# One decoder layer on one core: the sums and the inverse root of the second norm moved between engines, and the chunk inputs loaded in two halves

**Trace summary.** How to read it: one execution, slowest core, us unless ns; L and a number is a source line. 1 busy time by engine, 2 the same in 40 slices (tenths; PEclk the granted TensorE clock), 3 DMA queues, 4 the chain that set the end, 5 groups by cost and what they waited for, 6 DMA issues and landing times.

```text
span 1361.8 us, 28414 instructions
## 1 busy us (share of the span) xinstructions
PE 1310.3 (96%) x11178; PEld 1248.8 (92%) x11178; DVE 841.9 (62%) x1400; ACT 559.3 (41%) x814; POOL 380.0 (28%) x499
## 2 busy tenths in 40 slices
PE   6999999999999998998999999999989999999996
PEld 5999999999998797986999888789989999999996
DVE  4355545565556467997987542155878558755864
ACT  4424122222224343326877543234645224423444
POOL 4124334457991530202657522200000000000000
PEclk9999999999999899999999999999999999999998
DMA  9758778878424346436221688954355345533431
GB/s 135 213 172 261 243 236 267 265 226 264 127 81 131 56 111 91 105 84 126 78 63 47 205 312 288 311 189 148 107 153 173 109 124 164 179 104 118 127 91 66
DMA packets 248960, 216.25 MB, mean 159 GB/s; under 512 B 32065, under 2 KB 207305, under 8 KB 248858
## 3 DMA queue, kind: packets, MB, share of 16 engines
q1 hardware_dynamic: 207872, 139.03, 35.0%
q0 software_dynamic: 21648, 65.60, 16.1%
q10 hardware_dynamic: 19338, 10.23, 3.4%
HBM read 182.22 MB, written 31.41 MB: 157 GB/s over the span
## 4 chain that ended last, share of the span: by engine, by line
PE 89%; DVE 6%; ACT 2%; issue 1%; SPq 1%; DMA 1%; ACTq 0%; DVEq 0%
PE ps L852 33%; PE ps L946 16%; PE ps L996 10%; PE ps L1429 4%; PE ps L1322 4%; PE ps L1306 4%; PE ps L1139 3%; PE ps L1389 2%; DVE sg L2246 2%; PE ps L830 2%; PE ps L1503 1%; PE ps L1401 1%; PE ps L1087 1%; PE ps L1460 1%; PE ps L1337 1%
## 5 line engine op out<-in xcount | busy, mean ns | idle before, releaser
L2246 DVE TENSOR_TENSOR w_low<-wraw,w_high 128x1024 fp32r<-128x1024 f32 (+1 forms) x121 | 149.7, 1239 | 142.3 <-ACT w_high L1567 126.7
L1567 ACT ACTIVATE w_high<-wraw 128x1024 fp32r<-128x1024 f32 x75 | 79.4, 1060 | 242.9 <-PE ps L852 239.3
L852 PE MATMUL ps<-hn_high,w_high 128*128 128x272 f32 x704 | 146.4, 289 | 2.9 <-DVE w_low L2246 2.9
L852 PE MATMUL ps<-hn_high,w_low 128*128 128x272 f32 x704 | 146.3, 289 | 0.0
L852 PE MATMUL ps<-hn_low,w_high 128*128 128x272 f32 x704 | 145.9, 289 | 0.0
L852 PEld LDWEIGHTS ps<-hn_high,w_high 128*128 128x128 f32 x704 | 111.4, 189 | 3.0 <-issue 3.0
L852 PEld LDWEIGHTS ps<-hn_low,w_high 128*128 128x128 f32 x704 | 111.4, 190 | 0.0
L852 PEld LDWEIGHTS ps<-hn_high,w_low 128*128 128x128 f32 x704 | 110.5, 190 | 0.0
L852 PE MATMUL ps<-act_high,w_high 128*128 128x272 f32 x464 | 96.6, 289 | 2.1 <-DVE sg L2246 1.1
L852 PE MATMUL ps<-act_high,w_low 128*128 128x272 f32 x464 | 95.9, 288 | 0.0
L852 PE MATMUL ps<-act_low,w_high 128*128 128x272 f32 x464 | 95.7, 288 | 0.0
(11 more groups left out here) (459 smaller groups left out, 3177.2 us busy)
## 6 DMA issues: line engine op xcount, KB each, us to landing
wraw<-in_w_ffn_in SPq DMA_DIRECT2D x44, 512.0 KB, 5.5
wraw<-in_w_ffn_out SPq DMA_DIRECT2D x32, 512.0 KB, 4.7
wslot<-in_w_in SPq DMA_DIRECT2D x24, 512.0 KB, 3.9
sums_even<-in_w_ffn_in POOLq DMA_DIRECT2D x44, 256.0 KB, 4.2
scr_w<-sums_even POOLq DMA_DIRECT2D x44, 256.0 KB, 4.1
wfront<-scr_w SPq DMA_DIRECT2D x44, 256.0 KB, 3.4
wraw<-scr_w SPq DMA_DIRECT2D x44, 256.0 KB, 3.3
wfront<-in_w_ffn_in SPq DMA_DIRECT2D x33, 256.0 KB, 3.3
```

What stands on the lines that cost most here:

```text
L852: ins = pe.matmul(ps[:, bank + h, 0:HALF], a[:, k, :], x[:, lo_at(k) if x is x_lo else k, h * HALF:(h + 1) * HALF], start=(k == 0 and a is ...
L1567: act_e.activation(wh[:, j % 2, :, :], wraw[:, j, :, :], ACT.Copy).then_inc(s["hi_done"], 1)
L2246: return dve.tensor_tensor(o, a, b, op)
```

**Starting point.**

| what | value |
|---|---|
| median of three runs | 1368.82 us (1362.64 to 1369.23) |
| the profiled execution | 1363.46 us, its span 1361.8 us |
| TensorE busy (matmul) | 1310.3 us, 96% |
| VectorE busy | 841.9 us, 62% |
| ScalarE busy | 559.3 us, 41% |
| GpSimd busy | 380.0 us, 28% |
| chain that ended last | TensorE 89%, VectorE 6%, ScalarE 2% |
| mean granted clock of TensorE | 0.989 |

**Computes.**

```python
def _layer(x, attn_fn, s0_re, s0_im, p):
    h = x + 0.5 * _swiglu(_rms_norm(x, p['g_ffn1']), p['w_ffn1_in'], p['w_ffn1_out'])
    hn = _rms_norm(h, p['g_mix'])
    u, q, k, v, qi, ki, wi, gs, ga = _mixer_proj(hn, p['w_in'])
    s5_y, s_re, s_im = _s5_branch(u, s0_re, s0_im, p)
    att = attn_fn(q, k, v, qi, ki, wi) @ p['w_att_proj']
    mixed = jax.nn.sigmoid(gs) * s5_y + jax.nn.sigmoid(ga) * att
    h = h + mixed @ p['w_out']
    h = h + 0.5 * _swiglu(_rms_norm(h, p['g_ffn2']), p['w_ffn2_in'], p['w_ffn2_out'])
    return h, k, v, ki, s_re, s_im

def _rms_norm(x, g):
    xf = x.astype(jnp.float32)
    y = xf * lax.rsqrt(jnp.mean(xf * xf, axis=-1, keepdims=True) + EPS)
    return y.astype(x.dtype) * g
```

**Patch.** The adds of the squares of the second norm go from VectorE to the end of GpSimd's stream. The root and the reciprocal become a logarithm and an exponential on ScalarE. The load of the u tiles from memory is cut in two halves of eight transfers, the first placed ahead of the loads of q0, q1 and q2, the second ahead of q3, with their own semaphore for the first two tiles' stores. The constant's semaphore is merged into another, which makes room for the new one.

```diff
             sp.wait_ge(s["evac"], EV0 + first_tile["u"])
             sp.dma_start(out["kidx_prompt"][0, 0].rearrange("(t p) d -> p t d", p=P), ki4[:, 0:4, 0, :]).then_inc(s["kidx_out"], 16)
             sp.dma_start(out["kidx_sample"][0].rearrange("b s d -> (b s) d"), ki4[0:32, 4, 0, :]).then_inc(s["kidx_out"], 16)
+            def chunk_inputs_in(half):
+
+                for k in range(CH):
+                    sp.dma_start(uch[16 * k:16 * k + 16, 16 * half:16 * half + 16, 0:NC],
+                                 scr_u[k, 2 * half:2 * half + 2].rearrange("q (g c) n -> c (q g) n", c=GC)).then_inc(s["u_in"], 16)
+
+            sp.wait_ge(s["zeroed"], 3)
+            sp.wait_ge(s["u_first_out"], 16 * 4)
+            chunk_inputs_in(0)
             for i in range(3):
                 load_tile("q", i, C_Q)
-            sp.wait_ge(s["u_out"], 16 * 8)
-            sp.wait_ge(s["zeroed"], 2)
+            sp.wait_ge(s["u_out"], 16 * 4)
+            chunk_inputs_in(1)
             load_tile("q", 3, C_Q)
-            for k in range(CH):
-                sp.dma_start(uch[16 * k:16 * k + 16, :, 0:NC], scr_u[k].rearrange("q (g c) n -> c (q g) n", c=GC)).then_inc(s["u_in"], 16)
             for k in range(NS):
                 sp.dma_start(uch[64 + 16 * k:80 + 16 * k, :, NC:UC], scr_us[k].rearrange("q (g c) n -> c (q g) n", c=GC)).then_inc(s["u_in"], 16)
             for i in range(KV):
...
             pe.wait_ge(s["evac"], EV0 + first_tile["kv"])
-            pe.wait_ge(s["u_in"], 16 * (CH + NS))
+            pe.wait_ge(s["u_in"], 16 * (2 * CH + NS))
             for q in range(4):
                 for g4 in range(4):
                     gp = 4 * q + g4
...
                     act_e.wait_ge(s["sum_done"], DK - 1 + max(1, j - 2))
                 act_e.activation(square_of(k, j), hT[:, j, :], ACT.Square).then_inc(s["sq_done"], 1)
+            def inverse_root(k, b):
+
+                act_e.wait_ge(s["ssum_done"], k)
+                act_e.activation(rstd[:].rearrange("p (h n) -> p h n", h=2), ps[:, b:b + 2, 0:HALF], ACT.Ln, bias=epsc[:, 0:1],
+                                 scale=1.0 / D).then_inc(s["sqrt_done"], 1)
+                act_e.wait_ge(s["sqrt_done"], 2)
+                act_e.activation(rstd[:], rstd[:], ACT.Exp, scale=-0.5).then_inc(s["sqrt_done"], 1)
+
             def root(k, b=0):
                 act_e.activation(rootwarm, epsc[:, 0:1], ACT.Sqrt)
...
                         if f < f0 + m - 1:
                             tile_high_pair(g, f + 1, 0)
                             if f == 0:
-                                root(2, 6)
+                                inverse_root(2, 6)
                             for q in (1, 2):
                                 tile_high_pair(g, f + 1, q)
                             if f == 0:
...
                 act_e.activation(uT[:, i, SEQ:NT].rearrange("p (t n) -> p n t", t=NS),
                                  ps[:, 4 * half + 1, SEQ - HALF:HALF].rearrange("p (n t) -> p n t", t=NS), ACT.Copy).then_inc(s["evac"], 1)
                 act_e.wait_ge(s["evac"], EV0 + n + 1)
-                act_e.dma_start(scr_u[:, i].rearrange("t p n -> p t n"), uT[:, i, 0:SEQ].rearrange("p (t n) -> p t n", t=CH)).then_inc(s["u_out"], 16)
-                act_e.dma_start(scr_us[:, i].rearrange("t p n -> p t n"), uT[:, i, SEQ:NT].rearrange("p (t n) -> p t n", t=NS)).then_inc(s["u_out"], 16)
+                act_e.dma_start(scr_u[:, i].rearrange("t p n -> p t n"), uT[:, i, 0:SEQ].rearrange("p (t n) -> p t n", t=CH)).then_inc(s["u_first_out" if i < 2 else "u_out"], 16)
+                act_e.dma_start(scr_us[:, i].rearrange("t p n -> p t n"), uT[:, i, SEQ:NT].rearrange("p (t n) -> p t n", t=NS)).then_inc(s["u_first_out" if i < 2 else "u_out"], 16)
             def query_out(i):
                 n = first_tile["q"] + i
...
             page_loads(pool, 2)
+            for j in range(1, DK):
+                pool.wait_ge(s["sq_done"], DK + j + 1)
+                if j > 1:
+                    pool.wait_ge(s["sum_done"], DK - 1 + j - 1)
+                pool.tensor_tensor(running[2][:], square_of(2, 0) if j == 1 else running[2][:], square_of(2, j), ALU.add).then_inc(s["sum_done"], 1)
+
         @block.vector
         def _(dve):
...
                 for j in range(DK):
                     dve.scalar_tensor_tensor(out=hn[:, j, :], in0=hT[:, j, :], scalar=gains[:, k, j:j + 1], in1=rstd[:],
                                              op0=ALU.mult, op1=ALU.mult).then_inc(s["norm_done"], 1)
-
-            def root_inverse(k):
-                dve.wait_ge(s["sqrt_done"], k)
-                link(dve.reciprocal(rstd[:], rstd[:]))
             def block_low(j):
...
                             out_part_low(g, m, 1)
                         if f == 0:
                             tile_low_pair(0, 1, 2)
-                            root_inverse(2)
+                            dve.wait_ge(s["sqrt_done"], 3)
                         combine_gate(g, f)
                     combine_up0(g, f0 + m - 1)
                     gate2(f0 + m - 1)
...
                 cross_sums(i)
                 if i < 6:
                     block_low(i)
-                    if i:
-                        add_square(2, i - 1)
                     cross_low(i)
                 elif i == 6:
-                    add_square(2, 5)
                     cross_low(6)
                     tile_low_pair(0, 0, 0)
                 else:
-                    add_square(2, 6)
-                    add_square(2, 7)
                     cross_low(7)
                     block_low(6)
                     tile_low_pair(0, 0, 2)
                     block_low(7)
             ffn2()
-            dve.wait_ge(s["sqrt_done"], 3)
+            dve.wait_ge(s["sqrt_done"], 4)
             dve.reciprocal(finv[:, 0:4], finsq[:, 0:4])
             dve.reciprocal(finv[0:32, 4:5], finsq[0:32, 4:5]).then_inc(s["final_inverse"], 1)
             dve.wait_ge(s["final_inverse"], 1)
```

More of the change, by code:

```diff
@@ L401, in build @@
             "dve_step", "pool_step", "topk_step",
-            "pool_const", "early_pe", "early_act", "shift_mm", "shift_ev", "s5_scalars", "trig_done",
+            "u_first_out", "early_pe", "early_act", "shift_mm", "shift_ev", "s5_scalars", "trig_done",
             "prep_done", "input_mats_turned", "input_mats_out", "lag_kernels", "lag_kernels_out",
@@ L1016, in _ @@
             pe.sem_inc(s["mm_done"], MM0)
-            pe.wait_ge(s["pool_const"], 1)
+            pe.wait_ge(s["zeroed"], 1)
             pe.wait_ge(s["gain_row_in"], 32)
@@ L1738, in _ @@
             act_e.dma_start(gain_row, t["g_ffn1"]).then_inc(s["gain_row_in"], 16)
-            act_e.wait_ge(s["pool_const"], 1)
+            act_e.wait_ge(s["zeroed"], 1)
             def x_square(k):
@@ L2075, in _ @@
             pool.memset(ones[:], 1.0)
-            pool.memset(epsc[:], EPS).then_inc(s["pool_const"], 1)
+            pool.memset(epsc[:], EPS).then_inc(s["zeroed"], 1)
             for k in range(5):
@@ L2169, in _ @@
             pool.memset(toep[:].rearrange("p g n -> p (g n)"), 0.0).then_inc(s["zeroed"], 1)
-            pool.wait_ge(s["zeroed"], 1)
+            pool.wait_ge(s["zeroed"], 2)
             pool.wait_ge(s["ffn_ev"], FE0 + FFN_TILES)
```

**Outcome.** Faster: a run takes 0.65% less time than it did.

| what | before | after |
|---|---|---|
| median | 1368.82 us (1362.64 to 1371.89, five runs) | 1358.85 us (1356.93 to 1361.9, five runs) |
| profiled execution, its span | 1363.46 us, 1361.8 us | 1356.93 us, 1355.2 us |
| TensorE busy (matmul) | 1310.3 us | 1306.7 us |
| VectorE, ScalarE, GpSimd busy | 841.9, 559.3, 380.0 us | 839.3, 560.7, 391.0 us |

The ratio to before is 0.9935, with a 95% interval of 0.991 to 0.996: faster by 0.65%, that is 8.9 us of 1368.8, and by 5.5 to 12.3 us in the interval.

The account below looks back on a forecast made before the run. TensorE was taken to bound the kernel, so only its idle places pay. The terms -3.5 + 1.5 - 2.4 - 1 - 0.5 gave about -6 us from 1368.8; predicted 1362 us, between 1355.5 and 1367.5.

Parts of the forecast that it names:

- two places: Where TensorE stands still and the change touches it: the return of u (4.21 us idle) and the norm (992 to 996).
- The wait at the chunk inputs: At the return of u: next weights leave about 5 us sooner, only a 0.6 us eviction is awaited; 3.5 us off.
- What is given back at the first q tile: Eight half-size issues ahead of the first q tile's load make it some 3 us late; about 1.5 us given back.
- 2.4 us for the reciprocal: In the norm: an exponential of about 0.7 us replaces the 3.55 us reciprocal; chain and idle stretch shorten by 2.4 us.
- 1 us for the clock: Behind the norm's idle stretch: the 0.66 clock costs 1.3 us in four, of which 1 us is counted back.
- Sums on GpSimd: In the norm: sums on GpSimd end about when they did; relieving VectorE gives up to 0.5 us.
- The slower outcome: Halved loads cost whole issues, first q tile 4 to 6 us late, clock falls: about 1371 us; slower by over 0.5%: 0.06.

**Why the prediction was right, and which terms were off.**

The change makes the kernel faster by 0.65% (ratio 0.9935, interval 0.991 to 0.996; 1358.85 us after 1368.82). Two independent causes make up the gain, each worth 0.27% when it is done alone (ratios 0.9973 and 0.9973). One is that TensorE no longer waits at the chunk inputs for weights queued behind the loads of u: 4.21 us of idleness became 0.76. The other is that the 3.55 us reciprocal has left VectorE's path to the gate of the second block: 3.73 us of idleness became 1.27. Behind both the granted clock now stayed at 1.00, where it had been 0.70 and 0.66. Two terms of the forecast were off: a clock gain at the chunk inputs was left out of the sum, and a gain from moving the sums was counted that did not come.

**Where the kernel was bound.** The prediction said that the change pays only where TensorE stands still, in two places, and gave 1362 us between 1355.5 and 1367.5. The median came 3 us below that. The traces show no other place that the change makes faster: the stretch of u gave 3.43 us, that of the norm 3.91 us, 7.34 us in all against the 6 of the forecast. The median gained 8.9 us by the ratio. The rest, 1.6 us, has no place in the traces; it lies within the interval (5.5 to 12.3 us). In another series, of 35 runs of the kernel before and 12 of each half of the change, the two halves gained 3.6 and 3.7 us, together what the two stretches show.

**The wait at the chunk inputs: right, 3.5 us forecast.** It fell from 4.21 to 0.76 us, by 3.45. The next weights were to leave about 5 us sooner and left 4.1 us sooner (519.50 after 523.56 us): now they wait for the slot that q2's products free at 519.47 us, and no longer for SyncE. In the kernel before, four small loads of the sample columns, 4.55 us of issuing, stood between u's eight loads and these weights as well; the prediction named the eight only. The reading was that the wait named an eviction of q3, but that ScalarE did that eviction only after a weight tile that SyncE had issued behind u's loads. With the eight loads left whole, but put ahead of q3's weights, the chunk inputs waited 0.76 us too, which bears this out. In the execution that was profiled the order alone gained nothing, since q3's weights then came 10.1 us after their issue and TensorE stood 3.37 us ahead of q3; the stretch took 65.32 us, against 65.43 before and 62.00 with the halves. Over twelve runs that kernel took 1361.35 us after 1366.12 (ratio 0.9957), and four of them took 0.9932 of the time before or less, as the whole change does, so what the order alone brings is shown for that execution only.

**What is given back at the first q tile: right, 1.5 us forecast.** Its weights left 2.5 us later and took 5.1 us to land in place of 3.9, TensorE waited 1.23 us for them, and with small delays in the next tiles 1.66 us were given back (4.21 - 0.76 + 1.64 - 3.43). Eight issues of half size took 3.80 us, where 7.71 us were taken for eight whole ones. The size as such is not the reason, as the prediction took it to be: three of the whole ones took 0.51 us each, about as long as a half-size one (0.48 us), and only the last four took 1.09 us each, when several were still under way. Why the later ones are slow was not tested; that SyncE is held back while the loads before it drain is an inference from these rows.

**The clock at the chunk inputs: left out of the sum, and the largest miss.** The prediction priced a clock gain behind the norm only. Behind the 4.21 us of idleness the 128 matmuls of the chunk inputs took 5.86 us at a granted clock of 0.70 over 5.6 us; behind 0.76 us they take 4.22 us at 1.00, or 2.4 GHz. That is 1.64 us. With the loads whole but ahead of q3, the 3.37 us wait stood ahead of q3 and the 16 matmuls behind it stretched from 2.27 to 3.46 us, so the loss goes with the wait. The 0.70 is a stretch partly at 0.50, which is 1.2 GHz, and partly at 1.00; inside it stands this row of the kernel before:

```profile
531.00:533.00 2.00, 2.00 (x39) 2.00 (x38) 0.00 (x0) 0.71 (x2) 0.00 (x0) 0.50 0.00 0
```

The Trainium skill says in "TensorE: Matmul & The Clock Gate", section "What's actually happening", that the clock has these two levels only and that idleness brings the lower one. The trace agrees behind these waits. It also shows a low clock without idleness: from 464 to 468 us the kernel before and the one after both stand at 0.50, and TensorE is busy in all of the 20 us ahead of it.

**The norm: 2.4 us for the reciprocal and 1 us for the clock; both right, the second a little small.** The idleness fell from 3.73 to 1.27 us, 2.46 us. The stretch gave 3.91 us, so 1.45 us came from the clock. With root and reciprocal alone put back, the wait was 3.73 us again and the stretch 92.19 us, as before (92.18). The limit was named correctly: the silu starts as its table load ends, at 983.86 + 1.28 us. The forecast of the chain on ScalarE was short, though: it counted about 0.7 us for an exponential and no table load ahead of it. Each of the logarithm (0.72 us) and the exponential (0.66 us) had its own table load of 1.28 us. "ScalarE: Activation LUTs" of the Trainium skill, section "What ACT_TABLE_LOAD costs", gives about 1283 ns for the load and about 1380 ns of drain beside it, 2.66 us in all. The trace agrees on the load and shows no such drain: the second load starts 0.01 us behind the logarithm, and the exponential 0.02 us behind the load. By that page's section "Table sets: the hidden batching unit" the logarithm followed by the exponential needs one load; this trace shows two, and the measurement decides. By the rows the second load cost nothing, though no run left it out: it made VectorE wait 1.07 us for a split, but the silu's own table load follows a copy that waits for TensorE's product, and it ended at 985.14, after VectorE had finished the gate at 984.63.

**Sums on GpSimd: up to 0.5 us forecast, none found.** With the sums put back on VectorE and all else kept, the stretch took 88.22 us against 88.27, the ratio to before was 0.9932, and TensorE waited 1.3 us as with them on GpSimd. The last add on GpSimd took 1.41 us where one on VectorE took about 0.78 (1.55 / 2):

```profile
972.24 1.41 POOL L2252 TENSOR_TENSOR rstd<-rstd,sg 128x544 f32<-128x544 f32 x1 [4.74 <-ACT sg L1554]
```

"GPSIMD Engine Reference" of the Trainium skill, section "Engine selection", puts an elementwise operation with two inputs at about twice VectorE's time on GpSimd; these rows come near it (1.8 times). It is hidden, because GpSimd has 4.2 to 5.0 us of idleness between two adds.

**The slower outcome.** It was given as about 1371 us, if halved loads cost as much to issue as whole ones, with the first q tile 4 to 6 us late. Eight halves took 3.80 us in place of 7.71, the tile's weights landed 3.7 us late, and this did not come.

**What to carry to other kernels.**

When a wait names an eviction or a split, look at what that engine itself waited for; here a weight load, queued behind transfers that nobody was waiting for yet, held TensorE. Splitting such a block of transfers, so that each part fits the slack of the weight tile behind it, worked; moved whole, it moved the wait in the execution that was profiled. Price an idle stretch of TensorE as its length plus what the clock costs behind it, 1.4 to 2.3 us more here for gaps of 3.4 to 4.2 us, and take work off an engine only where a wait ends on it: the reciprocal did, the sums did not.

**What the runs showed of the hardware.**

- One weight load took 10.1 us from issue to use behind eight loads of 128 KB in pieces of 256 bytes on the same queue, against a median of 3.9 us. The eight loads themselves took 7.4 us each to land; at 64 KB each, 3.7 us (medians, the second half of u in the changed kernel).
- Issuing one of these loads took SyncE about 0.5 us at either size (0.48 us for 64 KB, 0.51 us for the second to fourth of 128 KB), but 1.09 us for each of the last four of eight of 128 KB in a row.
- The low clock appears at other places from execution to execution. The profiled executions showed it at 892 to 896 us (0.57) after the change and at 612 to 620 us (0.88 and 0.70) before, and a stretch of the index projection, in which TensorE was busy throughout, took about 28.3 us in four of the traces and 29.96 us in three. The 35 runs of the kernel before spread from 1358 to 1373 us, and the longer ones tend to have the lower mean clock (1358.37 us at 0.993, 1371.09 us at 0.979); spans of single traces can be compared only stretch by stretch.
- Two functions of ScalarE in a row, logarithm and exponential, cost two table loads of 1.28 us. Each began within 0.02 us of the end of the activation ahead of it, and the activation behind it started within 0.06 us.
